# A hybrid decoder step on one core: new keys scored over all decoding rows at once, and compression's jobs, key turns and the last projection reordered

**Profile.** How to read it: one execution, slowest core, us unless ns; L and a number is a source line. 1 busy time by engine, 2 the same in 40 slices (tenths; PEclk the granted TensorE clock), 3 DMA queues, 4 the chain that set the end, 5 groups by cost and what they waited for, 6 DMA issues and landing times.

```text
span 1330.1 us, 17246 instructions
## 1 busy us (share of the span) xinstructions
PE 1243.8 (94%) x6712; PEld 582.8 (44%) x6712; DVE 350.7 (26%) x881; ACT 222.6 (17%) x479; POOL 16.5 (1%) x26
## 2 busy tenths in 40 slices
PE   6998999999989999898998989999999998989998
PEld 3555767867533333333333324443344332433332
DVE  1553345513662112121111212121121121211113
ACT  2223033420341111111111111011111111111110
POOL 0000000000200000000000000000000000000000
PEclk9999989999989999999999999999999999999999
DMA  9545751179269999999999999998999999999995
GB/s 338 176 137 166 245 182 48 49 247 315 97 257 405 427 429 426 429 430 427 429 429 427 429 429 427 428 421 322 428 430 428 429 429 427 430 428 428 428 427 215
DMA packets 76371, 462.15 MB, mean 347 GB/s; under 512 B 19250, under 2 KB 34210, under 8 KB 51490
## 3 DMA queue, kind: packets, MB, share of 16 engines
q1 hardware_dynamic: 76322, 461.48, 85.6%
HBM read 458.48 MB, written 5.07 MB: 348 GB/s over the span
## 4 chain that ended last, share of the span: by engine, by line
PE 51%; DMA 37%; SPq 7%; DVE 2%; issue 1%; ACT 1%; DVEq 0%; ACTq 0%
DMA arena<-w_down 34%; PE banks L1215 12%; PE banks L1142 12%; PE banks L573 5%; SPq L1926 3%; PE banks L523 2%; PE banks L747 2%; PE banks L1336 2%; PE banks L1172 2%; DMA arena<-w_gu 2%; PE banks L1121 2%; SPq L235 1%; PE banks L1081 1%; PE banks L623 1%; SPq L262 1%
## 5 line engine op out<-in xcount | busy, mean ns | idle before, releaser
L1142 PE MATMUL banks<-arena 128*64 128x512 f32 x1984 | 442.6, 596 | 27.3 <-DMA arena<-w_gu 27.3
L1142 PEld LDWEIGHTS banks<-arena 128*64 128x64 f32 x1984 | 138.5, 137 | 303.1 <-issue 240.9
L1215 PE MATMUL banks<-arena 128*64 128x512 f32 x1056 | 236.1, 594 | 12.4 <-DMA arena<-w_down 12.4
L1272 DVE TENSOR_SCALAR arena<-banks 128x512 f32<-128x512 f32 x33 | 22.8, 692 | 474.1 <-PE banks L1142 445.6
L1215 PEld LDWEIGHTS banks<-arena 128*64 128x64 f32 x1056 | 73.7, 137 | 156.2 <-issue 121.7
L1245 ACT ACTIVATE arena<-arena 128x512 f32<-128x512 f32 x33 | 20.8, 630 | 541.4 <-DVE arena L1272 541.4
L1298 DVE TENSOR_TENSOR arena<-banks,arena 128x528 f32<-128x528 f32 x64 | 45.3, 708 | 177.6 <-PE banks L1121 177.6
L1989 PE MATMUL banks<-arena 128*128 128x512 f32 (+1 forms) x192 | 80.4, 578 | 0.0
L573 PE MATMUL banks<-arena 128*128 128x264 f32 x256 | 62.4, 399 | 0.5 <-ACT arena L786 0.5
L1121 PE MATMUL banks<-arena 128*128 128x264 f32 x256 | 61.2, 392 | 0.0
L1241 ACT COPY arena<-banks 128x512 f32<-128x512 f32 x33 | 19.3, 585 | 220.5 <-PE banks L1103 220.4
(11 more groups left out here) (338 smaller groups left out, 936.4 us busy)
## 6 DMA issues: line engine op xcount, KB each, us to landing
arena<-w_gu SPq DMA_DIRECT2D x128, 2048.0 KB, 23.9
arena<-w_down SPq DMA_DIRECT2D x64, 2048.0 KB, 24.6
arena<-w_in SPq DMA_DIRECT2D x9, 2048.0 KB, 11.6
arena<-cache_moba_k SPq DMA_DIRECT2D x16, 256.0 KB, 2.7
arena<-cache_moba_v SPq DMA_DIRECT2D x16, 256.0 KB, 2.7
arena<-w_out SPq DMA_DIRECT2D x2, 2048.0 KB, 11.3
arena<-cmp_w_k SPq DMA_DIRECT2D x1, 2048.0 KB, 9.1
arena<-cmp_w_v SPq DMA_DIRECT2D x1, 2048.0 KB, 15.7
```

Source lines behind the costliest of these rows:

```text
L1142: mm = nc.tensor.matmul(banks[64 * x:64 * x + 64, BG + b, :], xgT[:, c % 4, 64 * (c // 4):64 * (c // 4) + 64], w[:, D * b + 512 * x:D * b ...
L1215: mm = nc.tensor.matmul(banks[64 * x:64 * x + 64, BY, :], product[:, c, 64 * part:64 * part + 64], w[:, 512 * x:512 * x + 512], start=Fals ...
```

**Old kernel.**

| | before |
|---|---|
| time, median of 3 runs | 1330.0 us (1329.08 to 1341.65) |
| profiled execution, its own time | 1331.93 us |
| its span in the profile | 1330.1 us |
| PE busy | 1243.8 us, 94% |
| DVE, ACT, POOL busy | 350.7, 222.6, 16.5 us |
| chain that ended last, by engine | PE 51%, DMA 37%, SPq 7%, DVE 2% |
| 110 to 130 us | PE busy 15.94 of 20, granted clock 0.91 |
| 150 to 160 us | PE busy 8.64 of 10, clock 1.00 |
| 160 to 170 us | PE busy 8.67 of 10, clock 0.66 |
| 170 to 190 us | PE busy 20.00 of 20, clock 1.00, DMA share 0.55 |
| 230 to 270 us | PE busy 40.00 of 40, clock 1.00, DMA share 0.18 |
| 430 to 1300 us (experts) | PE busy 817.70 of 870, DMA share 1.00, 424 GB/s |

**Task.**

```python
DEC_BATCH, PAST_LEN, CMP_BLOCK, CMP_STRIDE, CMP_HIDDEN, HEAD_DIM = 8, 256, 32, 16, 256, 64

def compress(k, pos_emb, w1, w2):          # keys and values, prompt and cached rows
    idx = jnp.arange(n_c)[:, None] * CMP_STRIDE + jnp.arange(CMP_BLOCK)[None, :]
    blk = k[:, idx] + pos_emb[None, None, :, None, :]
    flat = blk.transpose(0, 1, 3, 2, 4).reshape(B, n_c, G, CMP_BLOCK * HEAD_DIM)
    return jax.nn.gelu(flat @ w1) @ w2

def paged(cache, new):                     # 256 cached rows and the new row of each request
    rows = cache[page_table].reshape((DB, past) + cache.shape[2:])
    return jnp.concatenate([rows, new], axis=1)

s_s = jnp.einsum('bqgrd,bqgnsd->bqgrns', qg, ks) * scale     # NSA, selected keys: 256 cached + 1 new
s_w = jnp.einsum('bqgrd,bkgd->bqgrk', qg, k_win) * scale     # NSA, window keys: 256 cached + 1 new
s   = jnp.einsum('bqhd,bqhnsd->bqhns', q, ks) * scale        # MoBA keys: 256 cached + 1 new
```

**Modification.**

- Products of the new keys, one column each, six per request (48 in all), are taken out of the request loop. Six products over all 8 requests' new keys (8 columns each) replace them; VectorE multiplies their result by a mask and sums it to one column each for NSA and MoBA, and two products with the identity write those columns into the score banks. GpSimd clears one more tile for their stationary operand.
- The compression jobs of the two prompt tiles come after eleven and after all but the last of the cached tiles.
- The turn of the first request's keys stands between the two value chains of the hidden layer; the key half of the small products stands ahead of the second request's turn, and a wait keeps it behind the GELU's read of its bank. VectorE writes each quarter of the hidden layer inside the loop of the four GELU quarters.
- The turn of K_B stands inside the V_B projection, between its two prompt tiles and its decoding rows.

```diff
@@ -316,6 +316,9 @@
...
         kc_sq, kc_ss = at(d_at + 5120, 2 * P), at(d_at + 5376, 4)
+        q_own = at(d_at + 5384, 4, 32)
+        own_done, own_summed = sem("own_done"), sem("own_summed")
+        cmp_jobs = [(0, q) for q in range(1, 9)] + [(1, q) for q in range(1, 4)] + [(0, 0)] + [(1, q) for q in range(4, 9)] + [(1, 0)]
         pieces = [(0, NC, 0), (1, 120, 9 - 8)]
@@ -453,6 +456,7 @@
...
             nc.gpsimd.memset(at(blk_at + 2368, 808), 0.0).then_inc(q_spread, 1)
+            nc.gpsimd.memset(q_own, 0.0).then_inc(q_spread, 1)
             pool.wait_ge(c_turned, 20)
@@ -480,7 +484,7 @@
...
                 else:
-                    i, q = divmod(job - 2, 9)
+                    i, q = cmp_jobs[job - 2]
                     pairs = rT[i][:, 2 * q:2 * q + 2, :].rearrange("p a (r c) -> p a c r", c=CST_R)
@@ -504,8 +508,8 @@
...
                 else:
-                    i, q = divmod(job - 2, 9)
-                    if job == 2:
+                    i, q = cmp_jobs[job - 2]
+                    if q == 0:
                         pe.wait_ge(prompt_in, 64)
@@ -516,13 +520,15 @@
...
                 for e in range(2):
-                    pe.wait_ge(c_out[e], [6, 10][i])
+                    pe.wait_ge(c_out[e], [7, 10][i])
                 for m in range(2):
...
                     mm.then_inc(hid_done, 1)
+                    if (i, m) == (1, 0):
+                        turn_keys(pe, 0)
 
@@ -542,18 +548,24 @@
...
             keys = kT[b % 2]
-            for c0, c1, new in ((0, 256, False), (256, 257, True)):
-                for br in range(2):
-                    rhs = (ksT, kwT)[br][:, SEQ + b:SEQ + b + 1] if new else keys[:, 256 * br:256 * br + 256]
-                    nc.tensor.matmul(banks[64 * br:64 * br + 64, S_NSA, c0:c1], q_nsa[:, 64 * b:64 * b + 64], rhs,
-                                     start=(b == 0 and not new), stop=(b == DB - 1), skip_group_check=True)
-                for j in range(4):
-                    rhs = kbT[:, j, SEQ + b:SEQ + b + 1] if new else keys[:, 512 + 256 * j:768 + 256 * j]
-                    mm = nc.tensor.matmul(banks[32 * j:32 * j + 32, S_MOBA, c0:c1], q_moba[:, j, 32 * b:32 * b + 32], rhs,
-                                          start=(b == 0 and not new), stop=(b == DB - 1), skip_group_check=True, tile_position=(0, 32 * j))
+            for br in range(2):
+                nc.tensor.matmul(banks[64 * br:64 * br + 64, S_NSA, 0:256], q_nsa[:, 64 * b:64 * b + 64], keys[:, 256 * br:256 * br + 256],
+                                 start=(b == 0), stop=(b == DB - 1), skip_group_check=True)
+            for j in range(4):
+                mm = nc.tensor.matmul(banks[32 * j:32 * j + 32, S_MOBA, 0:256], q_moba[:, j, 32 * b:32 * b + 32], keys[:, 512 + 256 * j:768 + 256 * j],
+                                      start=(b == 0), stop=(b == DB - 1), skip_group_check=True, tile_position=(0, 32 * j))
             mm.then_inc(qk_done, 1)
 
+        def own_scores(pe):
+
+            for br in range(2):
+                nc.tensor.matmul(banks[64 * br:64 * br + 64, 7, 256:256 + DB], q_cmp, (ksT, kwT)[br][:, SEQ:TOK], start=True, stop=True)
+            for j in range(4):
+                mm = nc.tensor.matmul(banks[32 * j:32 * j + 32, 7, 264:264 + DB], q_own[:, j, :], kbT[:, j, SEQ:TOK], start=True, stop=True, tile_position=(0, 32 * j))
+            mm.then_inc(own_done, 1)
+
         def packed(pe, i):
+            pe.wait_ge(bent, i + 3)
             pe.wait_ge(h_ready, 4 * (i + 1))
@@ -574,18 +586,21 @@
...
         def attend_pe(pe):
-            turn_keys(pe, 0)
+            packed(pe, 0)
             turn_keys(pe, 1)
-            packed(pe, 0)
             packed(pe, 1)
-            pe.wait_ge(q_spread, 3)
+            pe.wait_ge(q_spread, 4)
             cached_scores(pe, 0)
...
             pe.wait_ge(rows_out, 4)
+            own_scores(pe)
             for j in range(4):
...
             cached_scores(pe, 1)
+            pe.wait_ge(own_summed, 2)
+            for i in range(2):
+                nc.tensor.matmul(banks[:, S_NSA + i, 256:257], ident, soft[:, 16 + i:17 + i], start=False, stop=True, skip_group_check=True)
             turn_keys(pe, 3)
@@ -754,6 +769,8 @@
...
             for k in range(4):
+                if k == 2:
+                    copy_keys(act, nc.scalar.copy, (0, 2))
                 act.wait_ge(bent, k + 1)
@@ -766,7 +783,7 @@
...
         def attend_act(act):
-            copy_keys(act, nc.scalar.copy, (0, 2, 4, 6))
+            copy_keys(act, nc.scalar.copy, (4, 6))
             act.wait_ge(c_ms, 1)
@@ -826,14 +843,15 @@
...
             copy_rows(dve, nc.vector.tensor_copy, 1)
-            dve.wait_ge(q_spread, 2)
+            dve.wait_ge(q_spread, 3)
             dve.wait_ge(p_copied, 11)
...
                 nc.vector.tensor_copy(q_cmp[half, :].rearrange("p (b x) -> p b x", x=8)[:, :, 4 * g:4 * g + 4], src)
-                last = nc.vector.tensor_copy(q_moba[half].rearrange("p j (b x) -> p j b x", x=34)[:, :, :, g], qbT[half, :, SEQ:TOK])
+                nc.vector.tensor_copy(q_moba[half].rearrange("p j (b x) -> p j b x", x=34)[:, :, :, g], qbT[half, :, SEQ:TOK])
+                last = nc.vector.tensor_copy(q_own[half, :, 0:16].rearrange("p j (b x) -> p j b x", x=2)[:, :, :, g], qbT[half, :, SEQ:TOK])
             last.then_inc(q_spread, 1)
@@ -846,15 +864,16 @@
...
                 nc.vector.tensor_tensor(cube[k], cube[k], pre[k], ALU.mult).then_inc(bent, 1)
-
-        def attend_dve(dve):
-            copy_keys(dve, nc.vector.tensor_copy, (1, 3, 5))
-            for k in range(4):
+                if k == 2:
+                    copy_keys(dve, nc.vector.tensor_copy, (1,))
                 dve.wait_ge(h_chain, k + 1)
...
                                                    view(pre[k], g), ALU.add, ALU.mult).then_inc(h_ready, 1)
+
+        def attend_dve(dve):
+            copy_keys(dve, nc.vector.tensor_copy, (3, 5))
             dve.wait_ge(c_zero, 3)
@@ -866,6 +885,10 @@
...
             nc.vector.tensor_scalar(kc_ss, kc_ss, 1.0 / HD, EPS, ALU.mult, ALU.add).then_inc(c_ms, 1)
+            dve.wait_ge(own_done, 1)
+            for i in range(2):
+                nc.vector.tensor_tensor_reduce(own_new[:, i, :], banks[:, 7, 256 + DB * i:256 + DB * i + DB], const(("own_nsa", "own_moba")[i]), 1.0, 0.0,
+                                               ALU.mult, ALU.add, soft[:, 16 + i:17 + i]).then_inc(own_summed, 1)
             copy_keys(dve, nc.vector.tensor_copy, (7,))
@@ -1989,6 +2012,8 @@
...
 
+                    if between is not None:
+                        between()
                     if n == 0:
@@ -2026,10 +2051,11 @@
...
 
-                for n in range(6):
+                for n in range(5):
                     project(n)
...
                         turn(m)
+                project(V_B, lambda: turn(K_B))
                 compress_pe(pe)
@@ -2100,12 +2128,12 @@
...
 
-                for n in range(6):
+                for n in range(5):
                     evacuate(n)
...
                         copies(m)
-                    if n < V_B:
-                        roots(n)
+                    roots(n)
+                evacuate(V_B, lambda: copies(K_B))
                 compress_act(act)
```

More of the change, by code:

```diff
@@ L296, in build @@
         jobs_before = [0, 1, 2, 5, 8]
-        turned_in = {2: [K_CMP, K_WIN], 3: [Q_A], 4: [Q_B], 5: [K_B]}
+        turned_in = {2: [K_CMP, K_WIN], 3: [Q_A], 4: [Q_B]}
         turned_to = {Q_A: qaT, Q_B: qbT, K_B: kbT}
@@ L1969, in _, with project @@
                             mm.then_inc(n_turned, 1)
-                def project(n):
+                def project(n, between=None):
                     w = BLOCK_W[n]
@@ L2050, in _, with evacuate @@
                     nc.scalar.copy(xnT[:, 0:4, P * i:P * i + P], banks[:, 2 * i, :].rearrange("p (c n) -> p c n", c=4)).then_inc(n_kept[i], 1)
-                def evacuate(n):
+                def evacuate(n, between=None):
                     w = BLOCK_W[n]
```

**Effect.** The edit hardly moved the run time (-0.36%).

| | before | changed |
|---|---|---|
| time, median of 20 runs each | 1331.58 us | 1328.57 us (1324.66 to 1333.07) |
| ratio to before | 1 | 0.9964, 95% interval 0.9951 to 0.9978 |
| profiled execution, its own time | 1331.93 us | 1333.07 us |
| its span | 1330.1 us | 1331.2 us |

The ratio stands for 4.8 us (2.9 to 6.5) gained; 10.5 were forecast. The medians lie only 3.0 us apart, but both kernels' times are spread wide, and their means lie 5.0 us apart. The profiled execution of the changed kernel is the longest of its twenty, so its end must not be set against the end of the other trace; what can be read from it is the way up to the gates.

What follows compares the result with a forecast made beforehand. TensorE's chain of waits was taken to bound the kernel from 124 to about 300 us, its gains before 190 us moving the end one for one; 3.7 + 2.7 + 1.7 + 2.4 = 10.5 us gave 1319.5 us, range 1314 to 1326.

Steps and rivals of the forecast that it cites:

- Filling the wait for the prompt rows: Compression's start: cached tiles fill the 3.26 us wait, K_B's turn overlaps the last projection; 3.7 us gained.
- Key turn and small products around the GELU: After the hidden products: about 4 us of waits and slow products go, VectorE's longer loop takes back 1.3; 2.7 net.
- The clock around the first scores: Next key turn, 2.23 us against 1.53, and scores around it: clock holds once the idle is gone; 1.7 us gained.
- One-column products: Eight requests' new-key products: 3.1 us removed, wide and folding products cost some 0.7; 2.4 us net.

**Why the forecast was twice too large.**

**What happened.** TensorE's stream up to the gates bounds the kernel, and most of what it gains there moves the later stages. On the mean of two traces before and three changed, the output projection starts 5.7 us earlier (331.4 to 325.7 us): 4.3 us gained up to the hidden products, 1.7 lost from there to the first request's scores, 3.1 gained from there to the compressed keys' scores. The times give 4.8 us (2.9 to 6.5). The forecast had a gain there move the end one for one; on the mean of the traces it did not: at the first expert's down product 3.1 of the 5.7 us were left. The forecast of 10.5 us, 1319.5 us in all, had the direction and the place right, and one of its terms had the wrong sign: TensorE's wait for the GELU and the slow work behind it grew where they were to go (2.35 to 3.27 us of waiting, then 1.5 to 3.1 us of slow work), and this is the main cause of the shortfall. With only VectorE's late start taken away the kernel took 5.8 us less.

**Filling the wait for the prompt rows: right.** Compression's cached tiles were put into the wait for the prompt rows, and the turn of the MoBA keys into the last projection; this was forecast at 3.7 us. The wait fell from 3.26 to 0.63 us in the profiled execution, the transposes behind it no longer ran at a lowered clock, and the hidden products start 4.3 us earlier (mean 123.6 to 119.4).

**Key turn and small products around the GELU: the step that failed.** The forecast took 4 us of waiting and slow products away, gave 1.3 back for VectorE's longer loop, and put down 2.7 us gained. Measured, the stretch from the start of the hidden products to the first request's scores, which holds the same products and the same two key turns in both kernels, grew by 1.7 us (mean 41.2 to 42.8). That is 4.4 of the 4.8 us by which the traces fall short of 10.5. Two things were overlooked:

- The late GELU lets TensorE go idle. VectorE stood at its wait for GpSimd's clears, which wait for a key store, until 146.73 us in the profiled execution. It was bound to start late, and the forecast said so; but it took the stores to stay where they were, and the first clear started 0.7 to 1.8 us later than before, the GELU 1.0 to 2.1 us later. And it charged the longer loop (some 2.7 us a quarter, as forecast) only at the end of the last quarter. TensorE's new order, with half of the small products ahead of the second turn, needs the third quarter first, which came at 155.56 us, and it waited 2.35 to 3.27 us for it.
- After that idle time the granted clock fell, in all three traces of the changed kernel. The two halves of the small products and the turn took 2.83, 2.77 and 2.18 us where they take 1.61, 1.48 and 1.59 at full clock, 3.1 us more (1.5 in the trace that ended at 1324 us). The forecast assumed that the clock would hold once the old idle time was gone. The old order's shorter waits, 1.1 and 1.6 to 1.7 us, did not decide it: the small products behind them took 4.37 and 5.56 us in two traces and 3.15 and 3.13 in two others. The Trainium skill, "TensorE: Matmul & The Clock Gate", "HAM oscillation — how this bites in real kernels", describes such a pattern for waits on DMA: the wait throttles the engine, and the work behind it starts cold. The traces show the same behind a wait for VectorE (granted clock 0.77 from 150 to 160 us, where TensorE was busy for 7.65 of 10 us).

This cause was shown by a run. With VectorE's wait and its eight copies moved between the second and the third GELU quarter, and nothing else changed, the GELU started at 127.5 us, the gap was gone, the clock was 1.00 from 150 to 200 us, the first scores started at 157.1 us, and the kernel took 1322.8 us, 5.8 less than the changed kernel. The stretch from the hidden products to the first scores took 37.8 us there, 3.4 less than the 41.2 of before, so the gain of 2.7 us was there to be had. A late VectorE start and the clock loss behind it held back what the reorder could bring. Whether moving VectorE's wait would bring as much in the old order was not run.

**The clock around the first scores: partly right.** The low clock there was put down at 1.7 us by comparing a key turn of 2.23 us with one of 1.53. In the changed kernel those turns do run at full clock. But in a second trace of the kernel before they did so too, after small products of 3.15 us instead of 4.37. One profile had been taken for the rule, and on the mean of the two traces about half of this term, 0.9 us, was there to gain.

**One-column products: the mechanism right, the gain alone not measurable.** Taking the new keys' products out of the request loop was put down at 2.4 us (3.1 less 0.7). From the first request's scores to the compressed keys' scores, the trace of before without a low clock there took 23.2 us, the changed kernel 21.0: 2.2 us. With this part alone in the kernel the ratio was 1.0002 (0.9982 to 1.0023). Its one trace shows 1.6 us of low clock in the same stretch and 21.0 us without them; its output projection still starts at 328.0 us, ahead of both traces of before (333.1 and 329.7), but its first down product starts at 420.6, no longer ahead of them (421.4 and 420.2). The mean clock of its runs was 0.985 against 0.9865. No run settles whether the new order of products or chance lowered it.

**The parts do not add up as medians.** New keys alone gave a ratio of 1.0002; with the compression order and the last projection's order added, 0.9998; with the key turns and small products in their new places too, 0.9956. By the times the last step brings 4.5 us although it hardly starts the first scores earlier (162.8 us without it; 160.7, 162.8 and 163.1 with it). In the one trace without it the low clock behind the small products reached into the first scores and the next turn (2.41 us instead of 1.53); the traces account for 2.4 us of the 4.5 on the mean, and the rest stays open.

**What stays open.** Routing, from the output projection's start to the first expert's down product, took 88.3 and 90.5 us in two traces of the kernel before, 91.0 to 92.7 in three of the changed, and 92.2 to 92.6 in the three variants with a part moved or taken out. In the 20 us that start 40 us behind the output projection's start, TensorE was busy for the same 18.13 us in the traces of both kernels, at a granted clock of 0.80 and 0.65 before and 0.65, 0.66 and 0.64 changed. All six traces with the new keys' products moved are longer than both without. Ending attention earlier does not make the stretch longer in step: it took 92.6 us where the output projection started at 328.0 us and 92.2 where it started at 317.3. Whether the change as such lengthens it cannot be told from two traces of before. The Trainium skill, "TensorE: Matmul & The Clock Gate", "What's actually happening", calls the slow clock at a kernel's start "run-variable": one kernel showed 6, 11 or 14 slow products. No run here counts those, but the slow clock of a whole execution varies too: the twenty runs of the changed kernel lie between 1324.7 and 1333.1 us, the faster ones (up to 1326.7) at mean clocks of 0.990 to 0.992, the others at 0.984 to 0.991.

**What to carry to other kernels.**

When work is moved forward on the engine that bounds the kernel, follow the other engine's whole queue up to the value that it needs first: here a wait for an unrelated clear stood ahead of the GELU, and moving it back was worth about as much (5.8 us) as the whole change (4.8). A gap of 2 to 3 us on TensorE costs again in what follows it, 1.5 to 3.1 us here. And a term read from one stretch of low clock needs a second trace before it is put into a sum.

**What the hardware showed.**

- A group of 29 products of 15 columns took 2.99 us in three of the eight traces and 3.58 to 4.12 in the other five, at a lower granted clock. In the changed kernel it took 3.66 us, with TensorE busy for 10.00 of 10 us from 180 to 190 us at a clock of 0.81; in the kernel with the GELU moved forward it took 2.99, with TensorE busy for 9.52 of 10 us at 1.00. So neither busy time in that window nor the products alone explain the fall. An earlier clock loss does not either: in the kernel before the group took 2.99 us in the trace with a clock of 0.66 from 160 to 170 us, and 3.89 in the trace with 1.00 from 130 to 180. The cause is not shown.
- A wait on TensorE of 2.35 to 3.27 us was followed by a lower clock in three traces of three; waits of 1.1 and 1.6 to 1.7 us in two of four.
- The time of one unchanged program on one chip goes with its mean granted clock: the kernel before took from 1328.66 us at 0.990 to 1342.78 us at 0.980.
